# A two-block fp32 transformer kernel: per-tile first norm, column-block input weights, recurrence tables beside the projection

**Profile.** How to read it: one execution, slowest core, us unless ns; L and a number is a source line. 1 busy time by engine, 2 the same in 40 slices (tenths; PEclk the granted TensorE clock), 3 DMA queues, 4 the chain that set the end, 5 groups by cost and what they waited for, 6 DMA issues and landing times.

```text
span 2897.9 us, 30550 instructions
## 1 busy us (share of the span) xinstructions
PE 2510.7 (87%) x12170; PEld 2064.6 (71%) x12170; DVE 1094.2 (38%) x1632; ACT 495.0 (17%) x941; POOL 1021.5 (35%) x669
## 2 busy tenths in 40 slices
PE   2996246755989999999999999886899999999997
PEld 2984234544768888888887888675677888888885
DVE  4335765545163222222225440465253222222224
ACT  2110002453140000000003200344141000000001
POOL 3243264001252444333337452200163444433332
PEclk9998677996999999999999999998899999999999
DMA  5123013000141111111114221200040211111113
GB/s 143 59 54 35 10 23 101 1 4 15 58 145 36 52 53 57 44 45 44 44 44 160 64 55 37 88 1 8 22 168 30 61 49 52 58 44 44 44 44 123
DMA packets 159947, 160.92 MB, mean 56 GB/s; under 512 B 26664, under 2 KB 126888, under 8 KB 159808
## 3 DMA queue, kind: packets, MB, share of 16 engines
q1 hardware_dynamic: 137872, 140.91, 15.9%
q10 hardware_dynamic: 21936, 18.00, 2.6%
HBM read 135.57 MB, written 21.07 MB: 54 GB/s over the span
## 4 chain that ended last, share of the span: by engine, by line
PE 72%; DVE 4%; ACT 4%; issue 2%; POOL 1%; DMA 1%; SPq 0%; ACTq 0%; POOLq 0%; DVEq 0%
PE ps L221 21%; PE ps L223 20%; PE ps L222 20%; PE ps L1075 3%; PE ps L1105 3%; PE ps L1091 2%; ACT ex L1152 2%; DVE hbuf L440 1%; DVE hbuf L446 1%; PE ps L471 1%; PE ps L1080 1%; DVE hbuf L1436 0%; PE ps L1877 0%; PE ps L1830 0%; PE ps L364 0%
## 5 line engine op out<-in xcount | busy, mean ns | idle before, releaser
L215 POOL TENSOR_TENSOR wgt<-raw,ones 128x512 fp32r<-128x512 f32 x108 | 122.2, 1131 | 811.2 <-PE ps L223 736.4
L1294 POOL TENSOR_TENSOR mlp_w2h<-mlp_raw,ones 128x1024 fp32r<-128x1024 f32 x44 | 83.3, 1893 | 782.5 <-PE ps L223 695.5
L1425 DVE TENSOR_TENSOR mlp_f<-mlp_f,ps 128x1024 f32<-128x1024 f32 x44 | 53.7, 1221 | 802.4 <-PE ps L223 771.6
L1436 DVE TENSOR_TENSOR hbuf<-hbuf,ps 128x1024 f32<-128x1024 f32 x176 | 214.8, 1221 | 231.2 <-PE ps L223 231.2
L221 PE MATMUL ps<-mlp_w2h,mlp_fh 128*128 128x512 f32 x704 | 276.9, 393 | 11.1 <-issue 7.7
L221 PE MATMUL ps<-xh,mlp_w0h 128*128 128x512 f32 x704 | 275.0, 391 | 7.6 <-ACT mlp_f L1406 5.1
L221 PE MATMUL ps<-xh,mlp_w1h 128*128 128x512 f32 x704 | 275.8, 392 | 2.8 <-DVE xl L460 2.8
L222 PE MATMUL ps<-mlp_w2l,mlp_fh 128*128 128x512 f32 x704 | 275.8, 392 | 0.0
L223 PE MATMUL ps<-mlp_w2h,mlp_fl 128*128 128x512 f32 x704 | 275.7, 392 | 0.0
L223 PE MATMUL ps<-xh,mlp_w1l 128*128 128x512 f32 x704 | 275.7, 392 | 0.0
L222 PE MATMUL ps<-xl,mlp_w1h 128*128 128x512 f32 x704 | 275.6, 392 | 0.0
(11 more groups left out here) (364 smaller groups left out, 4819.9 us busy)
## 6 DMA issues: line engine op xcount, KB each, us to landing
mlp_raw<-in_w_ffn_in SPq DMA_DIRECT2D x44, 512.0 KB, 5.1
raw<-in_w_in SPq DMA_DIRECT2D x72, 256.0 KB, 3.1
h<-hbuf SPq DMA_DIRECT2D x24, 512.0 KB, 2.9
mlp_raw<-in_w_gate SPq DMA_DIRECT2D x22, 512.0 KB, 4.6
mlp_raw<-in_w_up SPq DMA_DIRECT2D x22, 512.0 KB, 5.3
mlp_raw<-in_w_down SPq DMA_DIRECT2D x22, 512.0 KB, 4.5
mlp_raw<-in_w_ffn_out SPq DMA_DIRECT2D x22, 512.0 KB, 4.7
raw<-in_w_out SPq DMA_DIRECT2D x32, 256.0 KB, 2.7
```

Of the source, the lines that this page charges most:

```text
L215: nc.gpsimd.tensor_tensor(split(wh), r, one, ALU.mult).then_inc(w_hi, 1)
L1294: nc.gpsimd.tensor_tensor(self.sh[j][:, b, :], self.raw[:, j, :], ones[:, 0:1].broadcast_to([P, D]), ALU.mult).then_inc(self.s[f"hi{j}"], 1)
L1425: v.tensor_tensor(self.f[:, :], self.f[:, :], ps[:, 2:4, :].rearrange("p b c -> p (b c)"), ALU.mult).then_inc(self.s["prod"], 1)
L1436: v.tensor_tensor(self.acc[:, i, :], self.acc[:, i, :], ps[:, b:b + 2, :].rearrange("p b c -> p (b c)"), ALU.add)\
```

**Starting point.**

| what | value |
|---|---|
| time, median of 3 runs | 2897.44 us (2897.29 to 2900.04) |
| profiled execution: its own time | 2899.69 us |
| its span | 2897.9 us |
| TensorE busy | 2510.7 us (87%) |
| VectorE busy | 1094.2 us (38%) |
| ScalarE busy | 495.0 us (17%) |
| GpSimd busy | 1021.5 us (35%) |
| mean DMA traffic | 56 GB/s |

**Reference program.**

```python
h = rms_norm(h_res, pre_mix_g[l])                 # 1040 rows: 16 meta tokens + 1024
q, k, v, u = split(einsum('bld,dc->blc', h, w_in[l]))   # 512 columns each
q, k = partial_rope(q, cos, sin), partial_rope(k, cos, sin)   # 16 of each 64 dimensions are turned
o = diff_attention(q1, q2, k1, k2, v, lam)
# the recurrence: 32 groups of 16 channels, 64 complex states each
dt = exp(log_dt); mag = exp(a_re * dt); ang = a_im * dt
ab_re, ab_im = mag * cos(ang), mag * sin(ang)     # x_t = ab * x_{t-1} + (f * b) u_t
y = real(c x) + d_skip * u
```

**Patch.**

- x arrives with one semaphore a tile. ScalarE squares a tile, GpSimd raises its mean square to the power -0.5, VectorE scales it, and it is transposed and split at once; the norm has no stage of its own.
- The weights of u, k and q arrive as twelve blocks of 128 columns by all 1024 rows (512 KB each), two raw buffers and four split ones. ScalarE makes the high part, GpSimd the low part. The v weights stay row blocks.
- u is worked out in three column chunks of up to 352 positions, four feature blocks each, with the transposes of tiles 5 to 8 between the steps of the first chunk.
- The parameters and the tables ctab and stab are worked out by VectorE before the meeting that ends in1. GpSimd builds the first batch's rows before it as well.
- The rotary rows of q and k are stored to DRAM, read back gathered on 128 partitions, turned with six VectorE operations in the fifth batch of the recurrence, and written back.
- In the recurrence ScalarE takes over five copies a batch out of PSUM from VectorE, and fB is built for eight of its nine lags. The loads of u for the recurrence go out after the meeting, from SyncE instead of ScalarE.

```diff
+    def act_sq1(act, i):
+        act.wait_ge(tile_in[i - 1], 16)
+        nc.scalar.activation(junk1[0:w, i % 2, :], x_tok[0:w, i, :], ACT.Square, scale=1.0 / 32,
+                             accum_out=stat[0:w, i, 0:1]).then_inc(t1_sq, 1)
+    def pool_root0(pool, i):
+        pool.wait_ge(t1_sq, i + 1)
+        nc.gpsimd.tensor_scalar(tmpa[:, i, 0:1], stat[:, i, 0:1], EPS, None, ALU.add).then_inc(root_eps, 1)
+        nc.gpsimd.tensor_tensor(rst[:, i, 0:1], tmpa[:, i, 0:1], mhalf[:, 0:1], ALU.pow).then_inc(t1_rooted, 1)
+    def pe_in1(pe):
+        for i in range(5):
+            pe_turn1(pe, i)
+        for c in range(3):
+            for m in range(4):
+                pe_u(pe, c, m)
+                if c == 0:
+                    pe_turn1(pe, m + 5)
+                if (c, m) == (1, 0):
+                    pe.wait_ge(t1_lo, 2 * N1)
+                    pe_ssm_params(pe)
+        pe.wait_ge(emptied[1], 6)
+        for m in range(4):
+            pe_step(pe, STEP_K + m, chunk_work(pe, 4 + m, x1, 0, L1))
+        for m in range(4):
+            pe_step(pe, STEP_Q + m, chunk_work(pe, 8 + m, x1, META, SEQ))
+        for i in range(N1):
+            pe_step(pe, STEP_V + i, v_work(pe, x1k, col1(i), w1(i), i == 0))
+    def act_in1(act):
+        for i in range(8):
+            act_sq1(act, i)
...
+            if 2 <= i < 6:
+                act_in1_hi(act, i - 2)
+            if i >= 3:
+                act_hi1(act, i - 3)
...
+        act_ssm_params(act)
...
+        act.wait_ge(tables_done, 1)
+        for i in range(N1):
+            n, w = STEP_V + i, w1(i)
+            act.wait_ge(step_done, n + 1)
+            act_cp(v1[0:w, i, :], ps[0:w, 3 * (n % 2), :], 1.0).then_inc(emptied[n % 2], 1)
+    def sp_in1(sp):
+        for i in range(4):
+            sp_x(sp, i)
+        sp_in1_raw(sp, 0)
...
+        sp_ssm_params(sp)
     def sp_ssm(sp):
...
+        load_us(sp)
         lags(0)
         for n in range(NB):
             if n + 1 < NB:
                 lags(n + 1)
+            if n == 0:
+                sp_rope_tables(sp)
+                sp.wait_ge(rope_out, 128)
+            if n in (1, 2):
+                sp_rope_in(sp, n - 1)
+            if n == 5:
+                sp_rope_new(sp)
+            if n == 6:
+                sp_rope_back(sp)
     # gpsimd
-        pool_weights(pool, 0, U_GLU)
+        pool_in1(pool)
+        pool.wait_ge(ssm_params_done, 1)
+        pool.wait_ge(w_split, N_IN1)
+        pool_ssm(pool, [0])
         pool.wait_ge(met, 3 * K["in1"])
-        pool_ssm(pool)
+        pool_ssm(pool, range(1, NB))
     # vector
+        loaded(v, "gb1")
+        for i in range(N1 + 2):
+            if i < N1:
+                dve_scale1(v, i)
+            if i >= 2:
+                dve_lo1(v, i - 2)
         dve_ssm_turned(v, link)
-        loaded(v, "gb1")
-        loaded(v, "x0")
-        loaded(v, "x", NT)
-        turn1.dve(v, link)
-        done()
         dve_ssm_params(v, link)
-        dve_rope(v, link)
-        done()
         dve_ssm_tables(v, link)
+        done()
         dve_ssm(v, link)
```

More of the change, by code:

```diff
@@ L52 @@
 BASE = 16512
-O_WH = 8192
+O_WH = 7808
 O_RAW = O_WH + NSLOT * 4096
-O_X = O_RAW + NRAW * 2048
+O_RAW1 = O_WH + 8 * 4096
+O_STAB = O_RAW1 + 8192
+O_X = 65536
 O_H = O_X + 66560
@@ L186, in _program @@
     ring = EVEN + ODD + HIGH
-    slot = [n % NSLOT for n in range(N_BLOCK1 - 4)] + ODD
+    slot = HIGH + [n % NSLOT for n in range(NSLOT)] + ODD
     slot += [ring[n % NSLOT] for n in range(U_O2[0] - N_BLOCK1)] + ODD + EVEN + HIGH + ODD
@@ L215, in pool_weights @@
-            nc.gpsimd.tensor_tensor(split(wh), r, one, ALU.mult).then_inc(w_hi, 1)
-            pool.wait_ge(w_hi, n + 1)
-            nc.gpsimd.tensor_tensor(split(wl), r, split(wh).bitcast(F32), ALU.subtract).then_inc(w_split, 1)
+            s, r = slot[n], raw[:, n % NRAW, :]
+            nc.gpsimd.tensor_tensor(wh[:, s, :], r, ones[:, 0:1].broadcast_to([P, 512]), ALU.mult).then_inc(w_hi, 1)
+            pool.wait_ge(w_hi, N_IN1 + n + 1)
+            nc.gpsimd.tensor_tensor(wl[:, s, :], r, wh[:, s, :].bitcast(F32), ALU.subtract).then_inc(w_split, 1)
@@ new lines, in _program, with sp_in1_raw @@
+    N_CHUNK, N_IN1 = 12, 20
+    RAW_IN1 = [0] * NRAW
+    chunk_w = at("chunk_w", [P, 4, 2, KT_D, P], F32R, O_WH)
+    chunk_raw = at("chunk_raw", [P, 2, KT_D, P], F32, O_RAW1)
+    v_raw = at("v_raw", [P, NRAW, 512], F32, O_RAW1)
+    w_in_k = w_in.rearrange("(k p) c -> p k c", p=P)
+    in1_landed = []
+    for n in range(N_IN1):
+        j = n % 2 if n < N_CHUNK else n % NRAW
+        RAW_IN1[j] += 16 if n < 4 or n >= N_CHUNK else 32
+        in1_landed.append((j, RAW_IN1[j]))
+    def sp_in1_raw(sp, n):
+        if n < N_CHUNK:
+            if n >= 2:
+                sp.wait_ge(w_split, n - 1)
+            j, dst = n % 2, chunk_raw[:, n % 2, :, :]
+            if n < 4:
+                sp.dma_start(dst, w_in_k[:, :, 1536 + n * P:1536 + (n + 1) * P]).then_inc(raw_in[j], 16)
+            else:
+                c0 = 512 if n < 8 else 0
+                for m in range(2):
+                    c = c0 + m * 256 + (n % 4) * ST
+                    sp.dma_start(dst[:, :, m * ST:(m + 1) * ST], w_in_k[:, :, c:c + ST]).then_inc(raw_in[j], 16)
+        else:
+            k = n - N_CHUNK
+            sp.wait_ge(w_split, max(N_CHUNK, n - NRAW + 1) if k else N_CHUNK - 1)
+            sp.dma_start(v_raw[:, k % NRAW, :], w_in[k * P:(k + 1) * P, 1024:1536]).then_inc(raw_in[k % NRAW], 16)
@@ new lines, in in1_parts, with act_in1_hi @@
+    def in1_parts(n):
+        if n < N_CHUNK:
+            return tuple(t.rearrange("p k c -> p (k c)") for t in
+                         (chunk_w[:, n % 4, 0, :, :], chunk_w[:, n % 4, 1, :, :], chunk_raw[:, n % 2, :, :]))
+        k = n - N_CHUNK
+        return wh[:, k, :], wl[:, k, :], v_raw[:, k % NRAW, :]
+    def act_in1_hi(act, n):
+        hi, lo, r = in1_parts(n)
+        j, count = in1_landed[n]
+        act.wait_ge(raw_in[j], count)
+        nc.scalar.copy(hi, r).then_inc(w_hi, 1)
@@ L219, in three, with pool_in1_lo @@
+    def pool_in1_lo(pool, n):
+        hi, lo, r = in1_parts(n)
+        pool.wait_ge(w_hi, n + 1)
+        nc.gpsimd.tensor_tensor(lo, r, hi.bitcast(F32), ALU.subtract).then_inc(w_split, 1)
     def three(pe, out, lhs, rhs, first, last):
@@ L261, in fm_work, with chunk_work, work, v_work @@
         return work
+    def chunk_work(pe, job, x, c0, n):
+        def work(bank):
+            pe.wait_ge(w_split, job + 1)
+            for k in range(KT_D):
+                pair = (chunk_w[:, job % 4, 0, k, :], chunk_w[:, job % 4, 1, k, :])
+                for j, (a, w) in enumerate(chunks_of(c0, n)):
+                    mm = three(pe, ps[:, bank + j, 0:w], pair, (x[0][:, k, a:a + w], x[1][:, k, a:a + w]),
+                               k == 0, k == KT_D - 1)
+            return mm
+        return work
+    def v_work(pe, xs, c0, w, first):
+        def work(bank):
+            for k in range(KT_D):
+                if first:
+                    pe.wait_ge(w_split, N_CHUNK + k + 1)
+                xh, xl = xs[k]
+                mm = three(pe, ps[0:w, bank, :], (xh[:, c0:c0 + w], xl[:, c0:c0 + w]), (wh[:, k, :], wl[:, k, :]),
+                           k == 0, k == KT_D - 1)
+            return mm
+        return work
     def tm_work(pe, unit0, nk, xs, c0, w, first, last):
@@ L512, in col1 @@
         return 0 if i == 0 else META + (i - 1) * P
[L514 to L528, removed]
+    N1 = NT + 1
@@ new lines, in _program, with sp_x @@
+    tile_in = [sem(f"tile_in{j}") for j in range(NT)]
+    t1_sq, t1_rooted, t1_scaled = sem("turn1_sq"), sem("turn1_rooted"), sem("turn1_scaled")
+    t1_turned, t1_hi, t1_lo = sem("turn1_turned"), sem("turn1_hi"), sem("turn1_lo")
+    def sp_x(sp, i):
+        if i == 0:
+            load(sp, "x0", x_tok[0:META, 0, :], io["meta"])
+        else:
+            sp.dma_start(x_tok[:, i, :], rows(io["x"][0], i - 1)).then_inc(tile_in[i - 1], 16)
+    def act_sq1(act, i):
+        if i == 0:
+            loaded(act, "x0")
+        else:
+            act.wait_ge(tile_in[i - 1], 16)
+        if i >= 2:
+            act.wait_ge(t1_sq, i - 1)
+        w = w1(i)
+        nc.scalar.activation(junk1[0:w, i % 2, :], x_tok[0:w, i, :], ACT.Square, scale=1.0 / 32,
+                             accum_out=stat[0:w, i, 0:1]).then_inc(t1_sq, 1)
@@ new lines, in pool_root0, with dve_scale1 @@
+    def pool_root0(pool, i):
+        pool.wait_ge(t1_sq, i + 1)
+        nc.gpsimd.tensor_scalar(tmpa[:, i, 0:1], stat[:, i, 0:1], EPS, None, ALU.add).then_inc(root_eps, 1)
+        eps_added[0] += 1
+        pool.wait_ge(root_eps, eps_added[0])
+        nc.gpsimd.tensor_tensor(rst[:, i, 0:1], tmpa[:, i, 0:1], mhalf[:, 0:1], ALU.pow).then_inc(t1_rooted, 1)
+    def dve_scale1(v, i):
+        w = w1(i)
+        if i == 0:
+            loaded(v, "x0")
+        else:
+            v.wait_ge(tile_in[i - 1], 16)
+        v.wait_ge(t1_rooted, i + 1)
+        if i >= 2:
```

(273 more changed lines are left out.)

136 lines of the change are left out of this document (57 added, 79 removed).

**Forecast.** The prediction took this part to be bound by its meetings, not by one engine. It summed 82 - 17 - 4 + about 5 to 66 us gained, the rest unchanged: 2831 us, range 2814 to 2850.

**After the run.** The kernel needs nearly the same time, 0.29% less.

The changed kernel takes 2889.65 us (median of 20 runs, 2882.27 to 2896.74); on the same chips the kernel before took 2897.05 us (20 runs). The ratio is 0.9971, 95% interval 0.9962 to 0.998: about 8 us are gained, where 66 were forecast. The profiled execution's span is 2887.2 us, beside 2897.9 us before.

What follows compares the result with a forecast made beforehand.

Steps and rivals of the forecast that it cites:

- the rest of the kernel keeps its time: Everything outside the first block's changed part: taken to keep its time, so the 66 us gain gives 2831 us.
- The start, from 58 to about 40 us: Front of the projection: with a norm per tile the first u step comes at about 40 us instead of 58.
- Transposes and parameters inside the projection take 8 us back; it ends at 250 us: Projection: four tiles' transposes, about 7 us, and the parameters move in, leaving about 10 us gain, end about 250 us.
- The meeting waits for the rotation to 272 us, the tables end at 332 us: After the projection: meeting no longer waits for rotation, nor recurrence for tables; 82 us with the earlier end.
- 17 us given back by the row building, first output 28 us after the meeting instead of 11 us after the tables: Before the recurrence: GpSimd must first build two more batches, nine operations of about 1.3 us each, u's load beside them.
- The lead at the first output: Start of the recurrence: 82 us from both ends of the projection, less 17 us for row building.
- The recurrence's period gains about 5 us and the turning of rows costs 4: Recurrence: period stays GpSimd's rows; shorter row building gains about 5 us, six rotary operations cost about 4 us.
- The attention follows at once: From recurrence to attention: the prediction's sum has no term for a wait here.
- Slower by late column blocks, or v's copies waiting for the tables: Projection, rival: late 256-byte-piece blocks and v's copies behind the sine stretch it over 80 us, to 2915 us; slower 0.03.

**Why the prediction was wrong.**

The forecast was 2831 us, a gain of 66 us from the first block alone; it came out at 2889.65 us. **The step that failed is "the rest of the kernel keeps its time"**, a loss put at nothing. The change lowered the base of the weight buffers from 8192 to 7808 bytes, while the activations that they are multiplied with stayed, and the 512-column matmuls behind the recurrence that read these weights paid: in the MLPs one starts every 232 ns (median) instead of every 227 ns. The program has 6336 such matmuls in the MLPs and 1824 in the gating and the other projections; at the mean difference of about 6 ns that is some 48 us. With the weight buffers behind the recurrence put back (and the raw buffers laid out behind them), the changed kernel took 2845.16 us against 2901.0 us for the kernel before, 0.9812, where the change as it stands has 0.9971. With only these buffers lowered, the kernel before took 2944.26 us, 1.0163. That is the main cause, shown from both sides: about 46 us of the 59 us that the forecast was off. The stages before kept their gain: with the address out of the way 56 us were left of the 66 forecast.

Step by step:

- *The start, from 58 to about 40 us.* The first projection matmul came at 40.3 us, as forecast. But in the kernel before it had been at 71.9 us: TensorE's busy time between 30 and 60 us was transposes, and 58 was a misreading. The lead was 31.6 us.
- *Transposes and parameters inside the projection take 8 us back; it ends at 250 us.* The projection took 197.3 us from first to last matmul instead of 187.5, so 9.8 us were given back. The matmuls put into it account for 6.0 us; the rest fits its start at the lower clock (0.77 granted in the mean from 30 to 60 us; in the kernel before it was 1.00 from the first projection matmul on). It ended at 237.6 us.
- *The meeting waits for the rotation to 272 us, the tables end at 332 us.* Both marks of the kernel before were read about 10 us late: VectorE began the tables at 260.2 us, and they ended at 322.4 us. The step was right in kind: in the changed kernel the tables are done by about 175 us, and TensorE is busy for all of the time from 120 to 210 us.
- *17 us given back by the row building, first output 28 us after the meeting instead of 11 us after the tables.* In the kernel before it came 19.5 us after the tables, and in the changed one 34.5 us after the meeting (238.3 and 272.8 us), so 15 us were given back. TensorE waited 19.9 us for u, whose eight loads take SyncE 9.11 us to issue and land last at 259.9 us. GpSimd's third batch was ready at 260.3 us as well. The load was thought hidden beside the row building, and it was not: from the first product with u to the first output another 12.9 us passed, which no row building could shorten:

```profile
238.33 9.11 SPq L554 DMA_DIRECT2D us<-ud  x8
...
247.96 6.38 SPq L1102 DMA_DIRECT2D msb<-kst  x8
...
259.03 1.26 POOL L1143 TENSOR_TENSOR fB<-fB,ftmp 128x512 f32<-128x512 f32 x1
...
259.89 2.10 PE L1258 MATMUL ps<-us,eA 128*128 128x130 f32 x8 [19.90 <-DMA us<-ud]
```

- *The lead at the first output* was 69.1 us, against 65 us (82 less 17). That it came so near is luck: the errors of the points above cancel.
- *The recurrence's period gains about 5 us and the turning of rows costs 4.* From first to last output it took 117.6 us instead of 111.3, 6.3 us longer. The first three batches came every 17.6 to 18.1 us instead of every 18.5 to 18.9, so the shorter row building did gain, but the batch in which VectorE spends 9.6 us on the turning took 24.5 us.
- *The attention follows at once.* This term was missing. The write-back of the turned rows is issued at 384 us, ahead of the last stores, and the first scores wait 12.35 us for it:

```profile
384.05 2.30 SPq L866 DMA_DIRECT2D k<-rope_new  x4
...
386.38 1.33 SPq L866 DMA_DIRECT2D q<-rope_new  x4
...
387.76 7.41 SPq L1121 DMA_DIRECT2D yd<-yb  x16
...
389.99 0.39 PE L1279 MATMUL ps<-zs,fB 128*128 128x130 f32 x2
...
402.73 0.85 PE L1375 MATMUL ps<-k,q 64*128 64x144 f32 x4 [12.35 <-DMA q<-rope_new]
```

The kernel before went from the last output to the first scores in 0.8 us. With the weight buffers behind the recurrence put back, leaving the write-back out as well took the wait from 8.36 to 0.78 us and the ratio from 0.9812 to 0.9765: 8 us by the wait, some 14 us by the times.

- *Slower by late column blocks, or v's copies waiting for the tables*, the rival of the forecast, did not happen: TensorE is busy for 30.00 us of each 30 from 120 to 210 us, and the tables were done before the first v step at 187.4 us.

The Trainium skill, in "TensorE: Matmul & The Clock Gate", section "Wait — 56ns, not 53.3ns?", has back-to-back matmuls of bf16 start every N ÷ 2.4 GHz and 2.5 ns, 215.7 ns for 512 columns. The traces here, of fp32r, have 227 ns at best in the MLPs and 232 ns with the weights 384 bytes off, so for these matmuls the distance is longer and depends on the addresses. The Trainium skill's "SBUF — State Buffer", section "Operand start alignment", asks for a multiple of the element size and says that its rule is about legality and not speed: every address here meets it, and the time still moved by 1.6%.

**What to carry to other kernels.**

A change of layout is a change of every instruction that reads the buffers moved. When matmuls run back to back, count them in equal stretches of an unchanged stage before and after (2205 against 2144 in 500 us): neither TensorE's matmul busy time, the clock nor the waits show 5 ns a matmul; the busy time of the weight loads fell with the count, from 413.7 to 402.4 us. If a layout leaves the choice, keep both operands of a matmul at the same address modulo 256 bytes, which had the shortest distance in all MLP runs here, and count again. When a gain is forecast from one stage, check in the diff which constants the other stages share with it. A write-back ahead of the next stage belongs in the sum, even where its data were ready long before.

**What the runs showed of the hardware.**

- The distance between two 512-column fp32r matmuls at 2.4 GHz depends on how stationary and moving operand lie to each other in a partition: 227 ns when the weights lie 0, 256 or 512 bytes lower than in the kernel before (whose weight and activation buffers start at the same address modulo 256), 232 ns (median, mostly 229 to 238 ns) when they lie 384 bytes lower. The weights, which were moved, are the stationary operand of gate and up and the moving one of down, and both were slow; with weights and activations moved alike, gate and up were at 227 ns again.
- The projection of the first block has other offsets in one kernel, as the rows of x have a pitch of 4160 bytes and so move on by 64 bytes modulo 256 from one to the next. Its 192 q matmuls of 512 columns (x is the moving operand, granted clock 1.00), sorted by the address of x less that of the weights modulo 256, start every 230.0 ns at 0, 231.3 to 231.7 at 64, 232.8 to 233.0 at 128 and 233.3 at 192. These means are the same in both kernels, though the weights lie 384 bytes lower in the changed one and so other rows of x have each offset. That bears out a period of 256 bytes.
- It is not the whole rule: with offset 0 these matmuls are at 230.0 ns and not at 227, and those of v, where x is the stationary operand, do not sort this way (232.8 ns at offset 0 in the kernel before, 231.0 in the changed one). No run says why.
- The eight loads of u, each into 16 partitions, took SyncE 9.11 us to issue; the first product waited for the last of them until 259.9 us.
